# Masked 32-column weights for the samples' cached attention, and memory row stores moved beside a merge

## The edit

Scores: a sample's query columns are copied into a zeroed tile `qm` of 32 columns, at the columns that are this sample's rows of the result. This tile becomes the stationary operand; the turned keys, 256 or 512 columns, become the moving one, and samples add into the same 32 rows of PSUM. The scores come out with rows on partitions, so the softmax no longer turns them. Values: the softmax weights are written into a zeroed tile of 32 columns for each sample, stationary; the values, 256 or 512 columns at a time, are moving. VectorE then picks each row's own head out of the columns, and TensorE turns the result. The paged stages have 3 slots in place of 4.

The stores of the prompt's memory rows (`mr`, `mo`) move from stages of their own, before group A, into the lane of group A's first merge. Their source `M` now lies in the ring of expert rows.

```diff
-                for u in range(mine // dblocks):
-                    col = (b * units + part * (mine // dblocks) + u) * per
-                    for pg in range(npg):
-                        for d in range(dblocks):
-                            last = nc.tensor.matmul(ps_s[:, pg, col:col + per], kt[:, i % 2, u * dblocks + d, pg * P:(pg + 1) * P],
-                                                    q[:, d, col:col + per], start=(d == 0), stop=(d == dblocks - 1))
+                for u in range(mine // dblocks):
+                    unit = b * units + part * (mine // dblocks) + u
+                    w = unit // in_half * WINDOW_ROWS
+                    for d in range(dblocks):
+                        last = nc.tensor.matmul(ps_s[w:w + WINDOW_ROWS, :], qm[:, unit, d, :], kt[:, i % 2, u * dblocks + d, :],
+                                                start=(unit % in_half == 0 and d == 0),
+                                                stop=(unit % in_half == in_half - 1 and d == dblocks - 1))
...
         def _(dve):
...
+            nc.vector.memset(flat, 0.0)
+            dve.drain()
+            for half in range(halves):
+                for d in range(dblocks):
+                    for j in range(per):
+                        lo = (half * in_half * dblocks + d) * WINDOW_ROWS + j
+                        nc.vector.tensor_copy(
+                            flat[:, lo:lo + (in_half - 1) * stride + 1:stride].rearrange("p (b u) -> p b u", u=units),
+                            Z[:, j * dblocks + d:8:per * dblocks, G.s0 + half * bh:G.s0 + (half + 1) * bh].rearrange("p u b -> p b u"))
+            dve.drain().then_inc(masked, 1)
...
 def stage_row_softmax(...)
-                for pg in range(npg):
-                    last = nc.tensor.transpose(ps[0:rows, pg * P:(pg + 1) * P], st[:, pg, :], n.ident)
...
+                for b in range(NS):
+                    w = b * per_sample % WINDOW_ROWS
+                    nc.scalar.copy(pt[:, :, b, w:w + per_sample], ps_t[:, :, b * per_sample:(b + 1) * per_sample])
...
 def stage_cached_values(...)
-                            for pg in range(npg):
-                                last = nc.tensor.matmul(ps[:, d, bass.ds(col, per)], vals[:, s, pg, c:c + P],
-                                                        pt[:, pg, bass.ds(col, per)], start=(pg == 0), stop=(pg == npg - 1))
+                    for c in range(0, wide, step):
+                        last = nc.tensor.matmul(ps[w:w + WINDOW_ROWS, c:c + step], pt[:, pg, b, :], vals[:, b % SLOTS, pg, c:c + step],
+                                                start=(b % bh == 0 and pg == 0), stop=(b % bh == bh - 1 and pg == npg - 1))
...
+            nc.vector.tensor_scalar(out[:, :], ps[0:rows, 0:dh], own[:, 0:1], None, ALU.mult)
+            dve.drain()
+            for u in range(1, units):
+                last = nc.vector.scalar_tensor_tensor(out[:, :], ps[0:rows, u * dh:(u + 1) * dh], own[:, u:u + 1], out[:, :],
+                                                      ALU.mult, ALU.add)
+                dve.drain()
...
 def memory_rows(...)
-        stage_memory_rows(nc, "mr", n, M, 0, o["p_mem_k"][0, 0], n.mem_keys)
-        stage_memory_rows(nc, "mo", n, M, 8, o["p_mem_v"][0, 0])
...
             def attend_memory():
+                if not second:
+                    stage_memory_rows(nc, "mr", n, n.M, 0, o["p_mem_k"][0, 0], n.mem_keys)
+                    stage_memory_rows(nc, "mo", n, n.M, 8, o["p_mem_v"][0, 0])
                 stage_memory_attend(nc, tag("ma"), n, G, Zm, Zm)
...
-        first_pace = pace | dict(lengths0=(8,), lengths2=(2.5, 8, 8, 0.5, 3, 14))
-        second_pace = pace | dict(lengths0=(7, 0.5, 6, 1, 5, 0.5, 0.5),
+        first_pace = pace | dict(lengths0=(2, 2, 12), lengths2=(2.5, 8, 8, 0.5, 3, 14))
+        second_pace = pace | dict(lengths0=(7, 6, 1, 5, 0.5, 0.5),
```

More of the change, by code:

```diff
@@ L104, in host_constants @@
     c["smp"] = np.concatenate([np.where(own, 0.0, NEG), same * 1.0, mine * 1.0, vm, va,
-                               np.broadcast_to(np.arange(9.0)[None], (ROWS, 9))], 1).astype(f)
+                               np.broadcast_to(np.arange(9.0)[None], (ROWS, 9)),
+                               row[:, None] // HG % NG == np.arange(NG)[None]], 1).astype(f)
+    c["own_head"] = (np.arange(NS * MH)[:, None] % MH == np.arange(MH)[None]).astype(f)
     c["peer"] = np.broadcast_to(np.arange(16.0, dtype=f)[None], (P, 16)).copy()
@@ L1427, in _, with stage_cached_scores @@
             update(NS // 2 - 1, 1)
-def stage_cached_scores(nc, tag, n, G, q, units, dblocks, npg, loads, load, st, SLOTS=4, PARTS=2, pace=0):
-    rows = q.shape[2]
-    per = rows // NS // units
+WINDOW_ROWS = 32
+def stage_cached_scores(nc, tag, n, G, Z, units, per, dblocks, npg, loads, load, st, SLOTS=4, PARTS=2, extra=None, kt=None):
+    rows, keys_n = NS * units * per, npg * P
     nt = units * dblocks
     mine = nt // PARTS
+    halves = rows // WINDOW_ROWS
+    in_half, bh = NS * units // halves, NS // halves
     with ExitStack() as es:
@@ L1441, in stage_cached_scores @@
         keys = sb("keys", [P, SLOTS, npg, nt * P])
-        kt = sb("kt", [P, 2, mine, npg * P])
-        width = mine * npg * P
+        kt = sb("kt", [P, 2, mine, keys_n]) if kt is None else kt
+        qm = sb("qm", [P, NS * units, dblocks, WINDOW_ROWS])
+        width = mine * keys_n
         ps_t = es.enter_context(nc.psum_tensor(tag + "_pst", [P, 2, 512], F32))
-        ps_s = es.enter_context(nc.psum_tensor(tag + "_pss", [P, npg, rows], F32))
-        turned, copied, scored = sem("turned"), sem("copied"), sem("scored")
+        ps_s = es.enter_context(nc.psum_tensor(tag + "_pss", [P, keys_n], F32))
+        turned, copied, scored, masked, extra_loaded = sem("turned"), sem("copied"), sem("scored"), sem("masked"), sem("extra_loaded")
         loaded = [sem(f"loaded{i}") for i in range(SLOTS)]
@@ L1453, in _ @@
         def _(sp):
+            if extra:
+                sp.dma_start(*extra).then_inc(extra_loaded, 16)
             for b in range(NS):
@@ L1458, in _ @@
                 load(sp, keys[:, b % SLOTS, :, :], b, loaded[b % SLOTS])
+            if extra:
+                yield 1.0
+                sp.wait_ge(extra_loaded, 16)
         @block.tensor
@@ L1476, in score @@
                 b, part = i // PARTS, i % PARTS
+                if i == 0:
+                    pe.wait_ge(masked, 1)
                 pe.wait_ge(copied, i + 1)
                 for u in range(mine // dblocks):
-                    col = (b * units + part * (mine // dblocks) + u) * per
-                    for pg in range(npg):
-                        for d in range(dblocks):
-                            last = nc.tensor.matmul(ps_s[:, pg, col:col + per], kt[:, i % 2, u * dblocks + d, pg * P:(pg + 1) * P],
-                                                    q[:, d, col:col + per], start=(d == 0), stop=(d == dblocks - 1))
+                    unit = b * units + part * (mine // dblocks) + u
[4 more added lines that the diff above has]
+                                                stop=(unit % in_half == in_half - 1 and d == dblocks - 1))
                 last.then_inc(scored, 1)
@@ L1500, in _ @@
                     act.wait_ge(scored, i - 1)
-                nc.scalar.copy(kt[:, i % 2, :, :], ps_t[:, i % 2, 0:width].rearrange("p (u k) -> p u k", k=npg * P)
+                nc.scalar.copy(kt[:, i % 2, :, :], ps_t[:, i % 2, 0:width].rearrange("p (u k) -> p u k", k=keys_n)
                                ).then_inc(copied, 1)
@@ L1505, in _ @@
         def _(dve):
-            for i in range(pace):
-                yield i / pace
-                G.bg(1)
+            flat = qm[:, :, :, :].rearrange("p u d r -> p (u d r)")
+            stride = dblocks * WINDOW_ROWS + per
+            nc.vector.memset(flat, 0.0)
[8 more added lines that the diff above has]
+            dve.drain().then_inc(masked, 1)
             yield 1.0
             dve.wait_ge(scored, steps)
-            nc.vector.tensor_copy(st[:, :, :], ps_s[:, :, :])
+            nc.vector.tensor_copy(st[0:rows, 0:keys_n], ps_s[0:rows, :])
 def stage_row_softmax(nc, tag, n, rows, st, npg, pt, direct=None, bias=None, block_bias=None, new_score=None,
-                      gate=None, keep=None, new_weight=None):
+                      gate=None, keep=None, new_weight=None, per_sample=None):
     keys = npg * P
@@ L1527, in stage_row_softmax @@
         ps_t = es.enter_context(nc.psum_tensor(tag + "_pst", [P, npg, rows], F32))
-        scored, biased, exped, weighted, turned = sem("scored"), sem("biased"), sem("exped"), sem("weighted"), sem("turned")
+        scored, biased, exped, weighted, turned, emptied = (
+            sem("scored"), sem("biased"), sem("exped"), sem("weighted"), sem("turned"), sem("emptied"))
         block = es.enter_context(stage_block(nc))
@@ L1533, in _ @@
             if direct is not None:
-                last = nc.tensor.matmul(ps[0:rows, 0:keys], direct[0], direct[1], start=True, stop=True)
```

(113 more changed lines are left out.)

## The computation

```python
def mem_attend(q, mk, mv):                       # q: sample, 1, 4 heads, 256
    s = jnp.einsum('bthd,bmhd->bhtm', q, mk).astype(jnp.float32) * (MEM_HEAD_DIM ** -0.5)
    pr = jax.nn.softmax(s, axis=-1).astype(mv.dtype)
    return jnp.einsum('bhtm,bmhd->bthd', pr, mv)

mk, mv = jnp.split(rms_norm(mem, p['norm_mem']) @ p['w_mem_kv'], 2, axis=-1)   # prompt: p_mem_k, p_mem_v
```

## The kernel as it stood

| what | value |
|---|---|
| median of 3 runs | 5223.09 us (5218.31 to 5227.11) |
| the profiled execution: time / span | 5220.67 us / 5218.9 us |
| mean granted TensorE clock | 0.852 |
| TensorE matmul busy | 4010.0 us (77%) |
| VectorE busy | 2705.6 us (52%) |
| GpSimd busy | 1272.5 us (24%) |
| mean DMA rate | 270 GB/s |

### Its profile

One profiled execution on the slowest core, in us unless ns is written; L12 is line 12 of the kernel. 1 busy time (PEld: TensorE's weight loads), 2 busy tenths in 40 slices (PEclk: granted clock), 3 DMA queues, 4 the chain that ended last, 5 costly groups with the idle time before them and its releaser, 6 DMA issues. The chain is left out here.

```text
span 5218.9 us, 42484 instructions
## 1 busy us (share of the span) xinstructions
PE 4010.0 (77%) x16480; PEld 3036.7 (58%) x16480; DVE 2705.6 (52%) x4025; ACT 439.8 (8%) x1011; POOL 1272.5 (24%) x790
## 2 busy tenths in 40 slices
PE   7798998889978877789578879881111499999962
PEld 6687887778867766678466777671111344444420
DVE  1112022240017967437549327657999866555576
ACT  1001010020010011201003100000000100000000
POOL 0000000000001344224324114224556222222246
PEclk9899999979988969979779769986555799999986
DMA  4433434414435889888878549965878699999998
GB/s 139 151 129 115 145 124 146 149 63 135 172 127 215 327 322 352 322 317 337 316 267 309 183 142 406 396 265 234 318 312 345 258 420 400 412 413 420 420 415 372
DMA packets 386426, 1410.64 MB, mean 270 GB/s; under 512 B 41938, under 2 KB 94914, under 8 KB 264386
## 3 DMA queue, kind: packets, MB, share of 16 engines
q0 software_dynamic: 113184, 824.23, 39.2%
q1 hardware_dynamic: 239650, 560.52, 29.7%
q10 hardware_dynamic: 33392, 23.19, 1.4%
HBM read 1380.32 MB, written 31.70 MB: 271 GB/s over the span
## 5 line engine op out<-in xcount | busy, mean ns | idle before, releaser
L2215 POOL DMA_INDIRECT ring<-in_peer_u,eid x256 | 464.7, 1815 | 2433.7 <-DVE gate L2301 1650.1
L2048 PE MATMUL m_ps<-hT,W 128*128 128x256 f32 (+1 forms) x3072 | 757.1, 403 | 53.7 <-DVEq L1022 18.8
L2048 PEld LDWEIGHTS m_ps<-hT,W 128*128 128x128 f32 x3072 | 606.5, 201 | 162.2 <-issue 25.5
L2220 DVE SCALAR_TENSOR_TENSOR ring<-ring,h 128x2048 f32<-128x2048 f32 x256 | 578.6, 2289 | 213.7 <-DMA ring<-in_peer_u,ex_eid 213.2
L2220 DVE SCALAR_TENSOR_TENSOR ring<-ring,hx 128x2048 f32<-128x2048 f32 x256 | 577.0, 2287 | 94.0 <-DMA ring<-in_peer_u,eid 56.9
L2215 POOL DMA_INDIRECT ring<-in_peer_u,ex_eid x256 | 393.3, 1536 | 606.9 <-DVE ring L2220 564.8
L2225 DVE SCALAR_TENSOR_TENSOR ex_s<-ring,ex_dots,ex_s 128x2048 f32<-128x2048 f32 x128 | 301.0, 2352 | 161.3 <-DMA ring<-in_peer_v,ex_eid 154.7
L2481 PE MATMUL ex_ps<-ex_right,ex_left 128*128 128x128 f32 x512 | 106.9, 375 | 352.8 <-DVE ex_left L2585 350.5
L537 PE MATMUL pr_ps<-hT,W 128*128 128x256 f32 (+1 forms) x1536 | 344.4, 387 | 3.6 <-DVEq L214 3.6
L2215 POOL DMA_INDIRECT ring<-in_peer_v,eid x128 | 205.8, 1608 | 563.1 <-DVE hx L2225 533.6
L2225 DVE SCALAR_TENSOR_TENSOR hx<-ring,dots,hx 128x2048 f32<-128x2048 f32 x128 | 301.0, 2351 | 69.4 <-DMA ring<-in_peer_v,eid 63.7
(11 more groups left out here) (519 smaller groups left out, 5359.2 us busy)
## 6 DMA issues: line engine op xcount, KB each, us to landing
W<-in_w_in SPq DMA_DIRECT2D x200, 1024.0 KB, 5.1
W<-in_w_branch SPq DMA_DIRECT2D x48, 1024.0 KB, 5.3
W<-in_w_out SPq DMA_DIRECT2D x32, 1024.0 KB, 6.0
ex_v<-in_peer_v SPq DMA_DIRECT2D x32, 1024.0 KB
hx<-in_peer_v SPq DMA_DIRECT2D x32, 1024.0 KB, 9.4
qT<-in_peer_v SPq DMA_DIRECT2D x32, 1024.0 KB, 9.1
h<-in_peer_v SPq DMA_DIRECT2D x32, 1024.0 KB, 9.4
W<-in_w_mem_kv SPq DMA_DIRECT2D x16, 1024.0 KB, 5.1
```

The lines of the kernel that those rows point to most:

```text
L2048: last = nc.tensor.matmul(ps[:, b, 0:C], n.W.slot(unit)[:, k, b * P:(b + 1) * P], rows[:, k0 + k, 0:C], start=(first and k == 0), stop=(fi ...
L2215: nc.gpsimd.indirect_dma_start(pick.row, None, table, bass.IndirectOffsetOnAxis(ids, 0)).then_inc(pick.landed[0], 16)
L2220: nc.vector.scalar_tensor_tensor(pick.row, pick.row, 1.0, h, ALU.mult, ALU.mult, accum_out=out).then_inc(pick.used[0], 1)
```

## On the chip

Run time stayed within half a per cent, down by 0.33%.

| kernel | median (range, runs) | against the kernel before, 95% interval |
|---|---|---|
| before | 5223.15 us (5218.31 to 5230.57, 6) | |
| after | 5204.95 us (5202.27 to 5216.65, 6) | 0.9967 (0.9955 to 0.998) |

The change takes 17 us from 5223 us by the ratio, between 10 and 24 us by its interval. The profiled execution of after took 5213.11 us, one of the slower of its six, so its stages are read against each other and not by its end.

The account below looks back on a forecast made before the run. The prediction took TensorE's path as the bound, with SyncE's page loads holding the selected stages. Gains of 14 us (row stores), 3 us (samples' memory) and 11 us (selected and window) sum to 28 us: 5195 us, between 5177 and 5214 us.

Parts of the forecast that it names:

- Row stores, forecast 14 us: Before group A: stores take 20 us with TensorE working under 6 us; beside the first merge only those 6 remain.
- Samples' memory attention, forecast an even exchange and 3 us of gain: Beside a merge: eight old score records take 0.95 us, four new ones about 1.0 us; 3 us gained elsewhere.
- fewer lane stages and dropped turns: In the samples' memory attention: fewer lane stages and no turns of the scores may give 3 us.
- the expert steps tied to the same places: In later stages: these start sooner by as much as is gained, while their expert steps keep their places.
- Selected and window attention, forecast 11 us: After a merge, nothing beside: long moving operands raise the clock from 0.50; net gain 11 us after 8 us of costs.
- The selected scores were forecast 6 us shorter: In the selected score stage: it can end some 6 us sooner, although SyncE's paged loads still take 35 us.
- the values were forecast hardly 2 us: In the selected value stage: it can end hardly 2 us sooner, as SyncE's paged loads take 35 us.
- this queue is the bound: In both selected stages: SyncE's paged loads take 35 us each, 1.1 us a page, unchanged, and limit the gain.
- the matmul time would halve: In selected and window attention: long moving operands let the clock rise from 0.50, halving the matmul time.
- The window's scores and values were to give 7 and 5 us: In the window stages, not held by page loads: about 7 of 18 us go in scores, about 5 in values.
- 8 us of cost were set for copies, picks and turns: In selected and window attention: eight ScalarE copies, the picks and the turns cost an estimated 8 us in all.
- The rival, 5239 us: Clock stays 0.50, samples' memory loads wait behind group B's gathers: 30 us lost against 14 gained; any slowdown over 0.2%: 0.05.

## Afterwards

### Why the prediction held in its range, and which steps failed

The forecast was 5195 us with a range of 5177 to 5214 us; 5204.95 us lies in it. But 28 us were forecast and 17 came, between 10 and 24 by the interval: the sum was some 11 us too high, and the width of the range, which began at 9 us of gain, held it. Main cause of the measured gain: two stretches of TensorE's path got shorter, and most of what they saved was kept. The row stores left a place where nothing ran beside them, and the samples' selected and window attention, which runs with nothing beside it, got a higher clock and smaller weight loads. With the stores moved alone the kernel took 5213.26 us, 11 us less than before (3 to 19 by the interval). With the new selected and window attention alone it took 5219.66 us, 6 us less with an interval that reaches zero, while its trace shows that stretch shorter by 9.7 us. With the new memory attention alone it took 5225.66 us, ratio 1.0. The three add to the 17 us of the whole, but each is uncertain by some 7 us, so that they fit so well is partly luck.

**Row stores, forecast 14 us: the mechanism was right, the size a little off.** The forecast took 20 us from the path and gave 6 us of matmuls back. The trace gave back 9.4 of 20.7 us. The term that was left out is a wait. The prompt's memory attention comes next in the same lane and loads the keys and values that the stores write. Its load of the keys was issued only when the store of the values had landed, 8.5 us after that store's issue, and TensorE waited 8.0 us for the keys, 4.5 us more than before.

**Samples' memory attention, forecast an even exchange and 3 us of gain: the exchange held, the gain failed.** TensorE's matmuls from the projection ahead to the end of group B's first merge took 358.3 us before and 358.2 us after. The failed step is that fewer lane stages and dropped turns would be worth something there. Nothing of that is seen in TensorE's time, and VectorE, which before ended the merge right behind TensorE, now ends it later, as its expert rows wait more for gathers (36.8 us of such waits, 28.3 before). TensorE stood still for 6.5 us in place of 1.0, and the gates' matmuls behind it ran at a granted clock of 0.50 and took 15.2 us in place of 11.1. That is 9.6 us lost, some 3.5 us of them won back in the next projection. The forecast also had the expert steps tied to the same places. The merge's places stayed, but the lane's order against them did not: 13 of the 72 expert rows now lie behind VectorE's wait for the memory values, 7 before. Two kernels tried for the cause. The merge, the wait at its end and the gates took 370.3 us together before and 379.9 us after. With the memory stages at their old place in the merge they took 382.7 us, with the old form of the values 380.9 us, and 10 rows lay behind the wait in both. The loss moved and stayed, so its cause is not settled.

**Selected and window attention, forecast 11 us: the sum was met, its terms were not.** The stretch got 11 us shorter. The granted clock went from 0.50 to 0.91 in the selected scores and 0.84 in the window's, so from the lower level, 1.2 GHz, to 2.4 GHz for most of the time. The Trainium skill, "TensorE: Matmul & The Clock Gate", Part 1 on the HAM clock gate, names these two states and calls the lower one the default. The trace agrees with both levels: the clock was 0.50 in all of the selected scores before, and 1.00 in the last sums after. That the clock counts is seen where nothing else changed: the 16 matmul records of the last sums took 3.6 us at 0.50 and 2.1 us at 1.00. But the new form also loads 32 columns of weights at a time in place of 128, the weight loads fell from 39.2 to 10.1 us in the selected scores, and no run separates the two.

The selected scores were forecast 6 us shorter and became so by 5.4 us; the values were forecast hardly 2 us and came to 0.8 us. SyncE went on taking 35 us for 32 page loads in each. That this queue is the bound was read from the rows of before, and a run shows it: with the page numbers fixed, so that nothing is read from the page table, the kernel took 5182.6 us, 22 us less than the changed kernel, and the issues of the selected values took 17.7 us. The step that failed is that the matmul time would halve. The window's scores and values were to give 7 and 5 us and gave 2.1 and 2.2 us; TensorE's busy time in the window's scores went from 19.4 to 17.1 us. Against that, 8 us of cost were set for copies, picks and turns, and only 1.0 us was seen between the selected scores and values and 0.1 us between the window's, the rest being inside the value stages; and the last sums, which the forecast didn't count, gave 1.5 us. (In the trace with these stages alone the last sums stayed at 0.50 and gave nothing, so the stretch gained 9.7 us there.) Too much gain and too much cost cancelled, and that is luck. The forecast's own terms add to 12 us and not to 11.

**The rival, 5239 us**, needed the clock to stay at 0.50 and the memory loads to wait longer. The first didn't happen. Of the second a little was seen: waits for the memory keys and values grew by 4 us (58.6 to 62.4 us).

### What to carry to other kernels

Before a matmul's form is changed for speed, find which engine ends that stage. Here the same change of form was worth some 10 us in the traces where TensorE ran alone at the lower clock, and nothing beside a merge, where the exchange was even and VectorE, behind its gathers, came to end the stage. And a faster engine meets the next bound at once: look at how long the issues of a stage's loads take, for in both selected stages that was the shortest that the stage could be. A store that is moved off the path into a lane still holds up the lane's next stage until it has landed. And a wait that moves in an engine's program order moves everything that is programmed behind it.

### What the runs showed of the hardware

- A busy TensorE isn't a fast one. In the selected scores of the kernel before, whose scores have 4-column moving operands, matmul records filled 39.73 of 41 us, and the granted clock was 0.50 throughout. In its window's values, where all records have 4 columns, they filled 13.79 of 13.79 us at 0.50. In the selected scores with 512-column moving operands 28.38 of 36 us were filled and the clock was 0.91.
- The gates' 96 records took 11.1 to 11.8 us in the four traces where TensorE waited 1.0 us ahead of them, and 15.23 us in the four where it waited 3.2 to 7.1 us. The last four also have the new memory values, so that the wait makes the gates slower is likely and not shown.
- A load whose page number SyncE reads first took 1.1 us to issue (35.19 us for 32), and 0.55 us with a fixed page (17.65 us for 32), while the issue record itself, 0.34 us with the read and 0.43 us without (medians), hardly tells them apart.
